# Gate, branch and up projections as plain f32 in four rotated column tiles

## The edit

The 12 gate pieces, the 6 branch pieces and all 22 up pieces are used whole, as f32, without `w_hi` and `stage_lo`; 16 pieces are still split. Their 66 tokens are taken in groups of 32, 32 and 2 and their 512 columns in four blocks of 128. Group n of block c goes to rows `(c + n) % 4 * 32` of the bank, so that the four blocks of a group stand in four column tiles. The bank then holds block c rotated by 32c rows. All 128 rows are copied to `tok` and turned by a transpose against an identity that is rotated by as much, which puts the tokens back in order. The scale of a token has to be rotated as well: `turn_roots` makes a 128 x 4 table of it by four small matmuls, and VectorE multiplies by it as it copies gate and up chunks (ScalarE copied the up chunks before). All eight banks are cleared at the start. In attention the second key tile (64 keys) is zero-filled to 128, and the two head groups take turns.

```diff
 def whole(piece):
-    return (piece[0] in ("q", "kv") or (piece[0] == "up" and piece[1] < 2 and piece[-1] == 0)
-            or (piece[0] == "down"))
+    return piece[0] in ("q", "kv", "gate", "branch", "up", "down")
...
+QUAD = 32
+GROUPS = (slice(0, QUAD), slice(QUAD, 2 * QUAD), slice(2 * QUAD, T))
...
+            def project_tiles(key, x, parts=(0, 1)):
+                name = ("raw", key)
+                ps = bank_for(name) if parts[0] == 0 else bank[BANK[name]]
+                for part in parts:
+                    w = whole_piece((*key, "piece", part))
+                    for k in range(QB):
+                        for n, tokens in enumerate(GROUPS):
+                            for c in range(QB):
+                                row = (c + n) % QB * QUAD
+                                last = nc.tensor.matmul(ps[row:row + tokens.stop - tokens.start, c * P:(c + 1) * P],
+                                                        x[:, part * QB + k, tokens], w[:, k * COLS + c * P:k * COLS + (c + 1) * P],
+                                                        start=(part == k == n == 0),
+                                                        stop=(part == parts_of(key) - 1 and k == QB - 1 and n == 2))
+                    signal((*key, "piece", part), last)
...
+            def turn_tiles(key):
+                wait_taken(pe, ("raw", key))
+                r = RAWS.index(("raw", key)) % TOK_SLOTS
+                ps = bank_for(key)
+                for c in range(QB):
+                    last = nc.tensor.transpose(ps[:, c * P:(c + 1) * P], tok[:, r, c * P:(c + 1) * P],
+                                               turned_ident[:, c * QUAD:c * QUAD + P])
+                signal(key, last)
+
+            def turn_roots(n, roots):
+                ps = bank_for(("roots", n))
+                for c in range(QB):
+                    last = nc.tensor.matmul(ps[:, c:c + 1], turned_ident[0:T, P - c * QUAD:2 * P - c * QUAD], roots, start=True, stop=True)
+                signal(("roots", n), last)
...
+            pe.wait_ge(banks_cleared, 8)
             pe.wait_ge(tables_loaded, 16)
...
-            for g in range(NKV):
-                for kt, (a, b) in enumerate(TILES):
-                    last = nc.tensor.matmul(ps[g * HD:(g + 1) * HD, 0:GQA * T],
-                                            kv_tok[0:b - a, kt, KV + g * HD:KV + (g + 1) * HD],
-                                            probT[0:b - a, kt, g, :], start=(kt == 0), stop=(kt == 1))
+            pe.wait_ge(padded, 2)
+            for kt in range(2):
+                for g in range(NKV):
+                    last = nc.tensor.matmul(ps[g * HD:(g + 1) * HD, 0:GQA * T], kv_tok[:, kt, KV + g * HD:KV + (g + 1) * HD],
+                                            probT[:, kt, g, :], start=(kt == 0), stop=(kt == 1))
...
             for i in range(2, UP_CHUNKS):
-                project(("up", i), m_hi, m_lo, parts=(0,))
-                turn(("up", i - 1))
-                project(("up", i), m_hi, m_lo, parts=(1,))
+                project_tiles(("up", i), m_f, parts=(0,))
+                turn_tiles(("up", i - 1))
+                project_tiles(("up", i), m_f, parts=(1,))
...
+            def take_tiles(key):      # VectorE, gates and up
...
+                nc.vector.tensor_tensor(tok[:, r % TOK_SLOTS, :].rearrange("p (a c) -> p a c", a=QB), blocks(name, P),
+                                        root_rows[:, :].unsqueeze(2).broadcast_to([P, QB, P]), ALU.mult)\
                     .then_inc(taken[BANK[name]], 1)
+            for b in range(8):
+                nc.vector.memset(bank[b][:, :], 0.0).then_inc(banks_cleared, 1)
```

More of the change, by code:

```diff
@@ L127, in _plan @@
     result("mq")
+    result("roots", 0)
     raw("conv", 0, parts=(1,))
@@ L165, in _plan @@
     raw("up", 0, parts=(1,))
+    result("roots", 1)
     raw("up", 1, parts=(1,))
@@ L219, in trunk @@
         h_f = sb("h_f", [P, KD, TK])
-        h_hi, h_lo = sb("h_hi", [P, KD, TC + T], f32r), sb("h_lo", [P, KD, TC + T], f32r)
+        h_hi, h_lo = sb("h_hi", [P, KD, TC], f32r), sb("h_lo", [P, KD, TC], f32r)
         m_hi, m_lo = h_hi[:, :, 0:T], h_lo[:, :, 0:T]
         m_f = h_f[:, :, 0:T]
-        tok = sb("tok", [TC, TOK_SLOTS, COLS])
+        tok = sb("tok", [P, TOK_SLOTS, COLS])
+        turned_ident = sb("turned_ident", [P, 2 * P])
+        root_rows = sb("root_rows", [P, QB])
         x_t = sb("x_t", [P, D])
@@ L272, in trunk @@
         sig, merged, merge_tmp = sb("sig", [P, 3 * KD, T]), sb("merged", [P, KD, T]), sb("merge_tmp", [P, QB, T])
-        a_hi = [h_hi[:, n * QB:(n + 1) * QB, TC:TC + T] for n in range(2)] + [sb("a_mem_hi", [P, QB, T], f32r)[:, :, :]]
-        a_lo = [h_lo[:, n * QB:(n + 1) * QB, TC:TC + T] for n in range(2)] + [sb("a_mem_lo", [P, QB, T], f32r)[:, :, :]]
+        a_attn, a_mem = sb("a_attn", [P, QB, T]), sb("a_mem", [P, QB, T])
         sb("rest_of_mem_hi_lo", [P, 2 * KD * MEM - (4 * KD + 3 * QB) * T])
@@ L326, in blocks, with turned @@
             return bank[BANK[name]][:, 0:count * width].rearrange("p (a c) -> p a c", c=width)
+        def turned(name):
+            return blocks(name, P)[:, :, 0:T]
         GAINED = []
@@ L339, in trunk @@
             at_b = slice(n * QB, (n + 1) * QB)
-            GAINED.append(("gain_ffn", m_f[:, at_b, :], m_hi[:, at_b, :], m_lo[:, at_b, :], at_b))
+            GAINED.append(("gain_ffn", m_f[:, at_b, :], None, None, at_b))
         X_INPUTS, MEM_INPUTS, FFN_INPUTS = (0, 1, 2), (3, 4, 5, 6), (7, 8)
@@ L355, in trunk @@
         squares, mean_ready, root_ready = sem("squares"), sem("mean_ready"), sem("root_ready")
-        k_normed, mk_normed = sem("k_normed"), sem("mk_normed")
+        k_normed, mk_normed, padded = sem("k_normed"), sem("mk_normed"), sem("padded")
         mk_squares = sem("mk_squares")
@@ L359, in trunk @@
         mmaxed, mrecip, mprobs_ready = sem("mmaxed"), sem("mrecip"), sem("mprobs_ready")
-        hi_taken, conv_split, merged_split = sem("hi_taken"), sem("conv_split"), sem("merged_split")
-        scale_ready = sem("scale_ready")
+        merged_split, ident_turned, scale_ready = sem("merged_split"), sem("ident_turned"), sem("scale_ready")
+        banks_cleared = sem("banks_cleared")
         tap_ready, silu_ready, act_ready = sem("tap_ready"), sem("silu_ready"), sem("act_ready")
@@ L494, in project, with parts_of @@
                     signal((*key, "piece", part), last)
+            def project_tiles(key, x, parts=(0, 1)):
[12 more added lines that the diff above has]
+                    signal((*key, "piece", part), last)
+            def parts_of(key):
+                return 1 if key[0] == "branch" else 2
             def transposes(name, sources, start=0):
@@ L590, in _ @@
             turn(("mq",))
+            turn_roots(0, one_stat("x", 0, T))
             project(("conv", 0), *with_halo, parts=(1,))
@@ L613, in _ @@
             ps = bank_for(("attn",))
-            for g in range(NKV):
-                for kt, (a, b) in enumerate(TILES):
-                    last = nc.tensor.matmul(ps[g * HD:(g + 1) * HD, 0:GQA * T],
-                                            kv_tok[0:b - a, kt, KV + g * HD:KV + (g + 1) * HD],
-                                            probT[0:b - a, kt, g, :], start=(kt == 0), stop=(kt == 1))
+            pe.wait_ge(padded, 2)
[3 more added lines that the diff above has]
+                                            probT[:, kt, g, :], start=(kt == 0), stop=(kt == 1))
             signal(("attn",), last)
-            project(("gate", 0), own_hi, own_lo, parts=(0,))
+            own_f = h_f[:, :, 0:T]
+            project_tiles(("gate", 0), own_f, parts=(0,))
             turn(("conv", 2))
-            project(("gate", 0), own_hi, own_lo, parts=(1,))
+            project_tiles(("gate", 0), own_f, parts=(1,))
             pe.wait_ge(mprobs_ready, 1)
@@ L628, in _ @@
             for j in range(1, GATE_CHUNKS):
-                project(("gate", j), own_hi, own_lo, parts=(0,))
-                turn(("gate", j - 1))
-                project(("gate", j), own_hi, own_lo, parts=(1,))
+                project_tiles(("gate", j), own_f, parts=(0,))
+                turn_tiles(("gate", j - 1))
+                project_tiles(("gate", j), own_f, parts=(1,))
                 if j == 1:
@@ L645, in _ @@
             for branch, half in BRANCHES:
[L646 to L651, removed]
+                wait_taken(pe, (("conv", 2), ("attn",), ("mattn",))[branch])
+                project_tiles(("branch", branch, half), (a_conv, a_attn, a_mem)[branch], parts=(0,))
+                turn_tiles(before)
                 before = ("branch", branch, half)
@@ L661, in _ @@
             project(("wo", 0), m_hi, m_lo, parts=(0,))
-            turn(before)
+            turn_tiles(before)
             project(("wo", 1), m_hi, m_lo, parts=(0,))
@@ L669, in _ @@
             wait_taken(pe, ("gain", 7))
-            project_whole(("up", 0), m_f, parts=(0,))
+            project_tiles(("up", 0), m_f, parts=(0,))
```

(79 more changed lines are left out.)

## The computation

```python
h = rms_norm(x, norm_mix)
b_c, c_c, x_c, q, k, v, mq, g = split(h @ w_in)
y_conv = (b_c * causal_dwconv(c_c * x_c, conv_w)) @ w_br_conv          # 512 -> 1024
y_attn = sliding_window_attention(norm(q), norm(k), v, ...) @ w_br_attn
y_mem  = memory_attention(norm(mq), norm(mk), mv) @ w_br_mem
g_conv, g_attn, g_mem = split(sigmoid(g + b_gate))                     # g: 1024 -> 3072
merged = g_conv * y_conv + g_attn * y_attn + g_mem * y_mem
x = x + merged @ w_o
h = rms_norm(x, norm_ffn)
up = causal_dwconv(h @ w_up, ffn_conv_w, ffn_conv_b)                   # 1024 -> 5632
gt, val = split(up)
x = x + (silu(gt) * val) @ w_down                                      # 2816 -> 1024
```

## Baseline

| what | value |
|---|---|
| median of 3 runs | 245.36 us (245.06 to 246.25) |
| the profiled execution's own time | 245.55 us |
| its span (slowest core, 3) | 243.8 us; cores 241.2 to 243.8 |
| TensorE busy | 228.6 us, 94% |
| VectorE busy | 181.9 us, 75%; of it 54 splits of 2.295 us, 122.8 us |
| ScalarE busy | 163.8 us, 67%; of it 54 roundings of 1.917 us, 102.3 us |
| GpSimd busy | 21.6 us, 9% |
| bytes moved | 76.49 MB, mean 314 GB/s |
| TensorE's waits after 95 us | 1.4 us on VectorE's conv product, 0.3 us on the residual |
| granted TensorE clock | 0.996 to 1.000 on all cores |

### Profiler output for the unedited kernel

One profiled execution on the slowest core, in us unless ns is written; L12 is line 12 of the kernel. 1 busy time (PEld: TensorE's weight loads), 2 busy tenths in 40 slices (PEclk: granted clock), 3 DMA queues, 4 the chain that ended last, 5 costly groups with the idle time before them and its releaser, 6 DMA issues.

```text
span 243.8 us, 2943 instructions; the slowest of 8 cores (241.2 to 243.8 us)
## 1 busy us (share of the span) xinstructions
PE 228.6 (94%) x1084; PEld 134.7 (55%) x1084; DVE 181.9 (75%) x203; ACT 163.8 (67%) x244; POOL 21.6 (9%) x23
## 2 busy tenths in 40 slices
PE   0499999999999999799999999999999999999993
PEld 0326777776666466566666665446666666653330
DVE  0304979887699999999976999799999999525001
ACT  2212873949996979978859874949999997335000
POOL 0001151002010200000000000040011122001000
PEclk9999999999999999999999999999999999999998
DMA  6999999999999999979999999999999999999931
GB/s 146 234 362 328 331 343 297 359 316 337 350 351 328 328 333 355 315 265 329 316 320 316 325 355 331 356 332 351 336 345 341 343 345 341 298 319 337 350 144 43
DMA packets 11272, 76.49 MB, mean 314 GB/s; under 512 B 1294, under 2 KB 1528, under 8 KB 2426
## 3 DMA queue, kind: packets, MB, share of 16 engines
q1 hardware_dynamic: 10816, 75.37, 92.2%
q10 hardware_dynamic: 442, 0.94, 1.6%
HBM read 76.04 MB, written 0.27 MB: 313 GB/s over the span
## 4 chain that ended last, share of the span: by engine, by line
PE 69%; DVE 17%; issue 5%; DMA 4%; ACT 3%; SPq 0%; ACTq 0%
PE bank L464 16%; PE bank L465 16%; PE bank L466 16%; DVE stage_lo L948 10%; PE bank L691 8%; PE bank L477 7%; DMA stage<-w_q_dram 4%; PE bank L501 3%; ACT w_hi L714 1%; DVE mem_lo L976 1%; DVE attention L965 1%; ACT inputs L814 1%; DVE merged L1182 1%; DVE merge_tmp L1179 1%; PE bank L598 1%
## 5 line engine op out<-in xcount | busy, mean ns | idle before, releaser
L948 DVE TENSOR_TENSOR stage_lo<-stage,w_hi 128x2048 fp32r<-128x2048 f32 x54 | 122.8, 2295 | 8.6 <-ACT w_hi L714 8.2
L714 ACT ACTIVATE w_hi<-stage 128x2048 fp32r<-128x2048 f32 x54 | 102.3, 1917 | 6.5 <-DMA stage<-w_mq_dram 3.7
L464 PE MATMUL bank<-w_hi,h_hi 128*66 128x512 f32 (+1 forms) x192 | 77.2, 402 | 0.0
L466 PE MATMUL bank<-w_hi,h_lo 128*66 128x512 f32 (+1 forms) x192 | 75.6, 394 | 0.0
L465 PE MATMUL bank<-stage_lo,h_hi 128*66 128x512 f32 (+1 forms) x192 | 75.6, 394 | 0.0
L466 PEld LDWEIGHTS bank<-w_hi,h_lo 128*66 128x66 f32 (+1 forms) x192 | 26.2, 137 | 18.2
L464 PEld LDWEIGHTS bank<-w_hi,h_hi 128*66 128x66 f32 (+1 forms) x192 | 26.4, 138 | 16.0 <-issue 0.7
L465 PEld LDWEIGHTS bank<-stage_lo,h_hi 128*66 128x66 f32 (+1 forms) x192 | 26.3, 137 | 15.6 <-issue 0.3
L732 ACT ACTIVATE tok<-bank,stat 66x512 f32<-66x512 f32 x14 | 9.6, 687 | 22.7 <-PE bank L466 13.4
L911 POOL TENSOR_TENSOR stat<-stat,neg_half 128x2 f32<-128x2 f32 (+3 forms) x7 | 11.2, 1599 | 140.4 <-DVE stat L981 140.4
L691 PE MATMUL bank<-stage,act 128*64 128x512 f32 x88 | 19.3, 593 | 0.0
(11 more groups left out here) (123 smaller groups left out, 187.0 us busy)
## 6 DMA issues: line engine op xcount, KB each, us to landing
stage<-w_up_dram SPq DMA_DIRECT2D x22, 1024.0 KB, 9.7
stage<-w_gate_dram SPq DMA_DIRECT2D x12, 1024.0 KB, 13.4
stage<-w_down_dram SPq DMA_DIRECT2D x11, 1024.0 KB, 12.8
stage<-w_conv_dram SPq DMA_DIRECT2D x6, 1024.0 KB, 28.5
stage<-w_branch_dram SPq DMA_DIRECT2D x6, 1024.0 KB, 6.8
stage<-w_o_dram SPq DMA_DIRECT2D x4, 1024.0 KB, 8.0
stage<-w_q_dram SPq DMA_DIRECT2D x4, 512.0 KB, 11.6
stage<-w_mk_dram SPq DMA_DIRECT2D x2, 1024.0 KB, 19.6
```

The costliest lines, as they stand in the source:

```text
L464: nc.tensor.matmul(dst, x_hi, hi, start=first, stop=False)
L466: return nc.tensor.matmul(dst, x_lo, hi, start=False, stop=last)
L714: nc.scalar.activation(w_hi[:, s % SPLIT_SLOTS, 0:WIDTH[PIECES[n]]], staged(n), ACT.Copy).then_inc(hi_ready, 1)
L948: nc.vector.tensor_tensor(stage_lo[:, n % STAGE_SLOTS, part], staged(n), w_hi[:, s % SPLIT_SLOTS, part].bitcast(f32), ALU.subtract).then_i ...
```

## Forecast, written ahead of the run

TensorE was taken to bound the kernel: 8.9 us saved on pieces, against 4.8 for wider turns, 4.6 for tiling changes and 2 for short passes, net about 2.5 us more. Forecast 247.5 us, range 241 to 266.

## Timing with the edit

Slower: a run takes 18.1% more time than it did.

The changed kernel takes 292.47 us (median of 4 runs, 289.13 to 295.52) against 245.81 us for the kernel before, run beside it: a ratio of 1.181, 95% interval 1.169 to 1.193. It is slower. In two of the four runs one die was over 1% slower at a lower granted clock; the ratio leaves them out (the other two took 289.13 and 291.57 us).

What follows compares the result with a forecast made beforehand.

Steps and rivals of the forecast that it cites:

- TensorE bounds the kernel: Where the change acts, TensorE is busy 228.6 of 243.8 us and from 95 us on waits only 1.7 us in all.
- relief for VectorE and ScalarE is worth nothing: The 38 splits that VectorE and ScalarE lose, 2.3 and 1.9 us each, free engines that nobody waits for.
- Four column tiles overlap as two do: In whole f32 pieces, 96 passes at 0.107 us make 2.57 us; over 40 pieces this saves 8.9 us.
- 2% (2 us in all) for short passes: On TensorE's 128-column passes: they issue a little less densely than long ones, adding 2 us.
- the danger that four overlap only as two: In the tiled pieces: 5.1 us a piece, total far above 300 us; chance one in eight.
- The turns: At 23 turns, moving 128 columns instead of 66 takes 0.43 instead of 0.22 us, adding 4.8 us.
- the changes of tiling: Two at each turn, 46 in all, 0.10 us each between undivided array and tiles, adding 4.6 us.
- the net forecast: Whole kernel: savings and additions on TensorE net to about 2.5 us more, 247.5 us.

## Review

### Why the prediction was wrong

The main cause of the 46.7 us: cutting each piece into 96 passes, where a split piece had 12, made TensorE use up its instructions faster than they are delivered beside a full stream of weights. In the profiled execution it stopped 17 times, for 28.4 us in all, at distances of about 128 passes (256 instructions) or multiples of that, with the piece it worked on already in its slot. With half the passes and the same columns the kernel took 253.4 us instead of 292.5, and had no such pause. With the tiles undone, 8 passes to a piece, it took 273.0 us and had none either, though its stream is some 30 us longer. With the instructions unchanged and 37 of the later weight transfers cut to a quarter (the rest of each piece is not loaded), the pauses vanished in the stretches of light traffic, and the time was 259.5 us.

Point by point:

- TensorE bounds the kernel, and relief for VectorE and ScalarE is worth nothing: right. VectorE lost 76 us of work and ScalarE 75 us, and no time came back.
- Four column tiles overlap as two do, 2.57 us a piece, and 2% (2 us in all) for short passes: right in kind, the price a little low. Two pieces, 192 passes, took 5.38 us start to start, 2.69 us a piece, which is 5% or 4.8 us over 40 pieces, and the danger that four overlap only as two was not met. The Trainium skill ("TensorE: Matmul & The Clock Gate", Part 3 on packing small matmuls) has matmuls in different tiles of the array run at the same time; these traces agree, for f32 passes that have 107 ns of columns each (a quarter of the 0.43 us for 512 columns) and start 28 ns apart.
- The turns (the four transposes of a finished chunk), 4.8 us for the wider moving side and 4.6 us for the changes of tiling: right in kind, a little high. 0.58 us a turn instead of 0.22 to 0.25 is 7.6 to 8.3 us over 23 turns. A turn took 0.43 us in the undivided version, so some 0.15 us of each goes with the two changes of tiling, where the sum had 0.20. The Trainium skill ("TensorEngine Tiling (Array Packing)", Key Properties) states that a change of the tiling mode drains TensorE; the 0.15 us agrees with a cost of that kind.
- "Short passes should not issue quite as densely as long ones; 2% on them is 2 us": this is the step that failed. It took the number of instructions as a small price on each pass, without a row behind it, and put nothing for their delivery. While instructions are there, the price is indeed the 5% above; but where a block of 256 runs out TensorE paused for up to 3.5 us, 28.4 us in all. The profile before had the count that leads there: 8 instruction packets of 16 KB in the whole run, at 12 passes to most pieces. At 96 passes a block lasts 3.6 us. The Trainium skill ("Runtime: NRT & Kernel Launch", Instruction fetch mechanics) says of the 16 KB boundary that its cost is "one DMA tail-bump, mostly hidden"; that holds for the version with 48 passes to a piece, which has 20 packets and no pause, and not for 35 packets beside 260 to 340 GB/s of weights, where the measurement decides.
- A second loss was not in the sum at all: the clock. Of the six pauses of over 2 us five were followed by a stretch at the lower of the two levels, 1.2 GHz, where passes start some 54 ns apart instead of 28. The granted clock of the slowest core was 0.963 on average, against 0.997 before; what it lost between 98 and 262 us comes to about 10 us (0.17 of 20 us, 0.09 of 22, 0.11 of 22, 0.04 of 18, 0.02 of 82). Other cores lost less: core 6, with 28.2 us of pauses, had 0.988. In the versions without pauses the cores had 0.997 to 1.000.

The parts nearly meet. The 28.4 us count from the modelled end of the pass before each pause; from start to start the 17 pauses cost about 4 us more, 32.5 us. With some 10 us of clock and 8 us of turns, less 5 us on the pieces, 1.7 us of waits that the kernel before had after 95 us, and 3 us by which the gates began earlier (82.0 instead of 85.1 us), that makes about 41 of the span's 43.5 us; the rest is open. How much of the clock's loss follows from the pauses alone was not separated by a run of its own. And without the pauses the net forecast, 247.5 us, was still low: the version with half the instructions took 253.4, with 2.87 us a piece.

### What to carry to other kernels

Before cutting matmuls into smaller ones, count instructions: in this kernel 256 of them (128 passes and their weight loads) are one 16 KB transfer that has to come through the DMA engines while they carry the weights. At one block in 7.7 us (48 passes to a piece of 2.87 us) nothing was lost, at one in 3.6 us beside 260 to 340 GB/s TensorE stood still for a tenth of the span. If tiles are wanted, use the widest that cover the rows (here two tiles of 64 rows with 256 columns each, and small ones for the last two rows only; even so the kernel was 3% slower than before), and look in the profile for waits put down to "issue" in the middle of a piece, and for the packets of the instruction queue.

### What the runs showed of the hardware

- The pauses come at blocks of 256 instructions of TensorE. In all 17 a 16 KB packet on the instruction queue ended 1.2 to 1.6 us before TensorE went on. The packets' own transfer took about 0.95 us with and without much traffic; in five of the six longest pauses it began only after TensorE had stopped.
- The refill's lateness depends on the traffic beside it: no pause with 87 to 103 GB/s, pauses of up to 3.5 us with 260 to 340 GB/s, for the same instructions.
- Four column tiles of 32 run plain f32 nearly at full overlap: 192 passes of 128 columns in 5.38 us, where full overlap would be 5.14. Two tiles of 64 with 256 columns come to 16 passes in 1.88 us, where it would be 1.71.
- A turn of 4 x 128 columns costs 0.43 us in an undivided stream and 0.58 us between tiled pieces.
- On the core with the longest span the granted clock fell to its lower level behind five of the six pauses of over 2 us; passes of 128 columns in four tiles then started 54 ns apart instead of 28.
